# Inverse roots of norms: exponential of minus half the logarithm in place of root and reciprocal

**Trace summary.** The page is one execution under the profiler, slowest core; times in us unless marked ns, Lnnn a source line. Parts: engine busy times, 40 slices in busy tenths (PEclk is TensorE's granted clock), DMA queues, the critical chain, the costliest instruction groups (busy, mean ns, idle before and its releaser), DMA issues. The chain is left out here.

```text
span 3608.5 us, 37604 instructions
## 1 busy us (share of the span) xinstructions
PE 3242.2 (90%) x14416; PEld 2277.8 (63%) x14416; DVE 1563.1 (43%) x2659; ACT 797.8 (22%) x1760; POOL 856.7 (24%) x528
## 2 busy tenths in 40 slices
PE   6979999969999798999998799958789889789997
PEld 5848767734444585776666344426567667578886
DVE  4574712331111566476645011134677522465552
ACT  3362211021111245322222111111222111211100
POOL 4314122310000430401003100013344322244342
PEclk9989999989999898999999899978889889999998
DMA  3242222138887120132232788842101121112221
GB/s 145 74 195 78 86 82 82 64 134 321 322 324 279 70 94 24 47 117 100 99 123 94 266 322 324 322 159 84 62 25 47 49 94 70 70 50 91 94 85 55
DMA packets 50374, 471.17 MB, mean 131 GB/s; under 512 B 5712, under 2 KB 6096, under 8 KB 26512
## 3 DMA queue, kind: packets, MB, share of 16 engines
q1 hardware_dynamic: 26784, 378.70, 28.9%
q0 software_dynamic: 20816, 76.03, 5.3%
q10 hardware_dynamic: 2592, 13.93, 1.0%
HBM read 507.70 MB, written 63.70 MB: 158 GB/s over the span
## 5 line engine op out<-in xcount | busy, mean ns | idle before, releaser
L597 PE MATMUL bank<-B,ring 128*128 128x256 f32 x4336 | 957.8, 381 | 36.3 <-PEq L2111 10.0
L597 PEld LDWEIGHTS bank<-B,ring 128*128 128x128 f32 x4336 | 828.2, 191 | 163.3 <-issue 47.8
L1888 PE MATMUL bank<-ring,B 128*128 128x512 f32 x1024 | 452.2, 600 | 1.8 <-issue 1.6
L581 POOL TENSOR_TENSOR ring<-ring 128x1024 f32<-128x1024 f32 x58 | 148.7, 2563 | 1278.6 <-DMA ring<-in_w_static 360.1
L725 ACT ACTIVATE B<-bank 128x256 f32<-128x256 f32 x356 | 136.1, 384 | 1009.3 <-PE bank L597 983.3
L597 PE MATMUL bank<-XT,ring 128*128 128x256 f32 x1344 | 310.7, 386 | 43.5 <-PEq L813 28.7
L1888 PEld LDWEIGHTS bank<-ring,B 128*128 128x128 f32 x1024 | 193.9, 192 | 237.8 <-issue 235.6
L597 PEld LDWEIGHTS bank<-XT,ring 128*128 128x128 f32 x1344 | 260.1, 194 | 85.9 <-issue 49.9
L506 PE MATMUL bank<-B,ring 128*128 128x512 f32 x704 | 307.3, 596 | 2.0 <-issue 2.0
L1958 DVE TENSOR_TENSOR B<-B,bank 128x512 f32<-128x512 f32 x46 | 31.6, 687 | 492.2 <-PE bank L1888 480.1
L506 PEld LDWEIGHTS bank<-B,ring 128*128 128x128 f32 x704 | 134.5, 191 | 164.4 <-issue 163.5
(11 more groups left out here) (478 smaller groups left out, 4059.3 us busy)
## 6 DMA issues: line engine op xcount, KB each, us to landing
ring<-in_w_expert SPq DMA_DIRECT2D x96, 2048.0 KB, 8.9
ring<-in_w_static SPq DMA_DIRECT2D x79, 2048.0 KB, 7.7
B<-in_w_expert SPq DMA_DIRECT2D x42, 2048.0 KB
slots_y<-B POOLq DMA_DIRECT2D x53, 512.0 KB, 27.0
B<-slots_x POOLq DMA_DIRECT2D x46, 512.0 KB
slots_x<-B POOLq DMA_DIRECT2D x23, 512.0 KB, 15.9
ring<-s_tables SPq DMA_DIRECT2D x4, 2048.0 KB, 8.5
s_tables<-tmp POOLq DMA_DIRECT2D x8, 512.0 KB, 3.8
```

Source lines behind the costliest of these rows:

```text
L581: pool.tensor_tensor(s(0), w(1, 0), w(1, 1), ALU.add).then_inc(made.up(), 1)
L597: ins = pe.matmul(out, left, right, start=start and k == 0, stop=k == 3, skip_group_check=not start)
L1888: ins = pe.matmul(bank[:, :], xbT[q % 2][:, k, :], slot[:, k, :], start=k == 0, stop=k == KT - 1)
```

**Timings so far.**

| what | value |
|---|---|
| profiled execution: time, span | 3610.05 us, 3608.5 us |
| PE (TensorE matmul) busy | 3242.2 us, 90% of the span |
| DVE busy | 1563.1 us, 43% |
| ACT busy | 797.8 us, 22% |
| POOL (GpSimd) busy | 856.7 us, 24% |
| granted TensorE clock, mean | 0.941 |
| reciprocals of head norms, L1107, x16 | 53.6 us, 3351 ns each |
| reciprocals of rms norms, L2078, x4 | 13.4 us, 3353 ns each |
| reciprocals after routing and experts, L1598 and L1765, x2 each | 6.7 us each pair, 3353 ns each |

**Computes.**

```python
def layer_norm(x, g, b):
    mu = mean(x); var = mean(square(x - mu))
    return (x - mu) * rsqrt(var + 1e-5) * g + b        # after the mixing and after the experts, each layer

def rms_norm(x, g):
    return x * rsqrt(mean(x * x) + 1e-6) * g           # four times in the last block

# in diff_attention, for each of 8 heads (128 wide), before the output projection
o = o * rsqrt(mean(square(o)) + 1e-5) * subln_g * (1 - lam_init)
```

**Change tried.** Each root on ACT becomes a logarithm on ACT, followed on ACT by an exponential with the scale -0.5, and the reciprocal on DVE goes. In the head norms four logarithms come before four exponentials. An exponential of one column that stood behind the root in the routing stage (L1551) goes too.

```diff
 # conv_and_memory_inputs, ACT
-                        act.activation(sq[:, h, :], sq[:, h, :], ACT.Sqrt).then_inc(m.tally("roots").up(), 1)
+                        act.activation(sq[:, h, :], sq[:, h, :], ACT.Ln).then_inc(m.tally("logarithms").up(), 1)
+                    for h in range(4 * (n - 1), 4 * n):
+                        act.wait_ge(*m.tally("logarithms").at(h + 1))
+                        act.activation(sq[:, h, :], sq[:, h, :], ACT.Exp, scale=-0.5).then_inc(m.tally("roots").up(), 1)
 # the same, DVE
-                    dve.reciprocal(sq[:, h, :], sq[:, h, :]).then_inc(m.tally("dve_step").up(), 1)
-                    dve.wait_ge(*m.tally("dve_step").last())
 # norm_and_route, ACT
-            act.activation(m.T[0], bk.bank(("var", l))[:, :], ACT.Sqrt, bias=m.small[:, LAYER_EPS]).then_inc(bk.free_sem(("var", l)), 1)
-            act.activation(m.v[:, 40:41], m.small[:, LAYER_EPS], ACT.Exp)
+            act.activation(m.T[0], bk.bank(("var", l))[:, :], ACT.Ln, bias=m.small[:, LAYER_EPS]).then_inc(bk.free_sem(("var", l)), 1)
+            act.wait_ge(*bk.read_done(("var", l)))
+            act.activation(rstd, m.T[0], ACT.Exp, scale=-0.5).then_inc(m.tally("reciprocals").up(), 1)
 # the same, DVE
-            dve.wait_ge(*bk.read_done(("var", l)))
-            dve.reciprocal(rstd, m.T[0]).then_inc(m.tally("reciprocals").up(), 1)
 # CombineAndNorm (after the experts): the same edit as in norm_and_route, without the one-column exponential
...
 # MeanSquare.take_root (four times in the last block), ACT
-        act.activation(self.root, bk.bank(key)[:, :], ACT.Sqrt, bias=self.m.small[:, CHANNEL_EPS]).then_inc(bk.free_sem(key), 1)
+        act.activation(self.root, bk.bank(key)[:, :], ACT.Ln, bias=self.m.small[:, CHANNEL_EPS]).then_inc(bk.free_sem(key), 1)
+        act.wait_ge(*bk.read_done(key))
+        act.activation(self.rstd, self.root, ACT.Exp, scale=-0.5).then_inc(self.ready.up(), 1)
 # MeanSquare.invert, DVE
-        dve.wait_ge(*self.m.banks.read_done(("ms", self.tag)))
-        dve.reciprocal(self.rstd, self.root).then_inc(self.ready.up(), 1)
```

More of the change, by code:

```diff
@@ L1763, in normalise @@
         dve.memset(m.v[:, 41:42], 0.0).then_inc(bk.free_sem(("mean2", l)), 1)
-        dve.wait_ge(*bk.read_done(("var2", l)))
-        dve.reciprocal(self.rstd, m.T[0]).then_inc(m.tally("reciprocals").up(), 1)
         dve.wait_ge(*m.tally("reciprocals").at(1))
@@ L1802, in scale @@
         act.wait_ge(*bk.made(("var2", l)))
-        act.activation(m.T[0], bk.bank(("var2", l))[:, :], ACT.Sqrt, bias=m.small[:, LAYER_EPS]).then_inc(bk.free_sem(("var2", l)), 1)
+        act.activation(m.T[0], bk.bank(("var2", l))[:, :], ACT.Ln, bias=m.small[:, LAYER_EPS]).then_inc(bk.free_sem(("var2", l)), 1)
+        act.wait_ge(*bk.read_done(("var2", l)))
+        act.activation(self.rstd, m.T[0], ACT.Exp, scale=-0.5).then_inc(m.tally("reciprocals").up(), 1)
         for k in self.act_tiles:
```

**Effect.** Run time stayed within half a per cent, down by 0.31%.

The changed kernel takes 3600.0 us and the kernel before, beside it, 3611.81 us (medians of 12 runs each; the runs of before lie between 3601.05 and 3629.61 us, all but one of after between 3592.2 and 3603.26 us). One run of the changed kernel took 11006.51 us at a granted clock of 0.405 and one of the first experiment's kernel 3686.06 us at 0.912; the medians count them, the ratios and intervals leave both out. The ratio is 0.9969, 95% interval 0.9956 to 0.9983: faster by 0.31%, about 11 us. The profiled execution took 3600.09 us, with a span of 3598.5 us and a mean granted TensorE clock of 0.94.

The account below looks back on a forecast made before the run. TensorE was taken to bound the kernel on average but to wait in six norms. With table switching, 8.7 us (norms), 2 us (softmax loads) and 1 or 2 us more made about 12 us: 3594 us, range 3583 to 3600 us.

Parts of the forecast that it names:

- Six norms exposed, 1.45 us each: Two norms after the experts, four in the last block: TensorE waits for them; 8.7 us saved with table switching.
- A table switch between logarithm and exponential: At each changed norm on ACT: the pair likely loads a table in between, costing 1.28 us more.
- Head norms worth nothing: Convolution stage: little expected from sixteen reciprocals, 53.6 us of DVE, beside an unbroken row of products.
- the rival: Convolution stage: table switches make ACT empty banks late, TensorE stalls, norms' gain eaten; 3610 us, no chance of its own given.
- Routing norms have slack: Routing stage: DVE waits for the router's product, which does not read the inverse root, so two reciprocals have slack.
- the traffic beside GpSimd: Less of it, together with a shorter standstill, may give 1 or 2 us more; no place named.
- Three softmax loads gone, 0.7 us each: Before softmax on ACT, right after a product: norms leave the exponential's table behind, so three loads go; 2 us.
- The sum of about 12 us: Whole kernel: total gain expected if logarithm and exponential switch tables at each norm.
- Its 19 us without a switch: Whole kernel: total gain if one table serves both functions, with 2.73 us per norm and 16.4 us for six.

Follow-up runs that it names:

- the first experiment: Against the kernel before, only the two norms after the experts and the four in the last block changed: 3606.73 us against 3609.89 us, ratio 0.9983.

**Why the prediction had the right gain and too low a time.**

The main cause of the measured 0.31% is the serial chain of the six norms (one after each layer's experts, four in the last block) for whose tiles TensorE waits, or behind the last one the kernel's output. In the trace a 3.35 us reciprocal on DVE gave way to a 1.28 us table load and a 0.63 us exponential on ACT, and from the first activation to the first multiplication each took 2.66 us in place of 4.11 us: 1.45 us, six times, 8.7 us. The forecast time missed by its base, the time of the unchanged kernel, which was taken 5.5 us too low.

- Six norms exposed, 1.45 us each: right. TensorE's standstill after the first layer's experts went from 10.42 to 8.98 us, that ahead of the last block's mixer from 9.99 to 8.54 us. Behind two of the six what waits is the next norm's sum (12.76 to 11.31 us and 6.91 to 5.46 us), and behind the last no product follows. With these six norms alone changed the kernel took 0.9983 of its time before (interval 0.9971 to 0.9995), about 6 us less; 8.7 us, or 0.24%, lies in that interval.
- A table switch between logarithm and exponential, argued from a Sigmoid that loaded a table right behind a Tanh, as if loads came function by function: right in what it foretold, in part by luck in its reason. The trace has a load ahead of every logarithm (or row of four) and another ahead of every exponential (or row of four). But that Tanh, which had a 1.28 us load of its own before, ran without one behind the new exponential, so one table does serve two functions; why logarithm and exponential did not share one, no run shows. The Trainium skill, on its page "ScalarE: Activation LUTs", section "Table sets: the hidden batching unit", counts one load for ln and then exp, since one set holds both functions; this kernel's four norms of the last block show four loads for the logarithms and four for the exponentials, so here the pair costs two, and the measurement decides. With an exponential in the logarithm's place in five of the norms (no inverse root is then computed) the load between vanished, the mixer's products waited 7.26 us in place of 8.54, and the kernel took 0.9949 of the time before (interval 0.9933 to 0.9964).
- Head norms worth nothing: right. With these alone changed DVE had 27 us less to do in the first layer's convolution stage, and the stage's products took 104.09 us in place of 104.08; the kernel's ratio was 1.0002 (0.9991 to 1.0013). Nor did the rival come about that the table loads among these products make ACT empty banks late. Only from the stage's last product to the next stage's first the standstill fell, from 1.11 to 0.94 us.
- Routing norms have slack: right for the 1.45 us themselves, since DVE waited 1.94 us in place of 0.49 us for the router's product. Behind it the choice of experts got 0.7 us shorter per layer: from the router's first product to the first product of the ranks (the tokens' places in their expert's row) it took 17.92 to 17.95 us in both layers of the two traces with these norms changed, and 18.66 to 18.69 us in both layers of the three traces without. One DVE step there took 0.68 us beside GpSimd's multiplications and 0.17 us after their end, the traffic beside GpSimd that the prediction named; for the other 0.22 us no run shows the reason. The traces have the gain at the experts' first product too, 43.31 to 43.63 us behind the router's first in place of 43.85 to 44.95 us. It is smaller in the first layer of the full change, where the rank products took 1.12 us at a granted clock of 0.50 in place of 0.66 us at 1.00. These two norms were not timed alone.
- Three softmax loads gone, 0.7 us each: right, 0.69 to 0.70 us in the trace, 2.1 us in all, and TensorE's waits for these activations fell from 5.3 to 3.2 us.
- The sum of about 12 us: right, by 3611.81 - 3600.0 = 11.8 us between the medians, and 11 us by the ratio. With an interval of 6 to 16 us, so close a hit is partly luck. The terms are borne out by the traces: 8.7 us of norms, 2.1 us of softmax loads and, where the prediction had put 1 or 2 us without working them out, 1.4 us behind the two routing norms. Its 19 us without a switch are 19.4 to 20.4 us by its own terms.
- The base, and with it the time of 3594 us and the range of 3583 to 3600 us: this step failed. The 12 us were taken from 3606.29 us, a median of three runs, though these three lay 8.1 us apart and the profiled execution took 3610.05 us. Over 12 runs, those three among them, the same kernel's median is 3611.81 us, and over 23 runs beside the experiments 3609.89 us. The base was 5.5 us too low, and so the time came out 6 us above the forecast, at the very upper edge of the range. The range held the uncertainty of the gain and none of the base, although the unchanged kernel's runs spread over 3598.8 to 3629.61 us, more than twice the gain.

Times spread so even where nothing was changed. From the first product to the convolution stage's first sum of squares the code is the same in both kernels. The view by stretches of it (columns as the page's engines: length, busy us of PE, PEld, DVE, ACT, POOL, granted clock, DMA share, GB/s), before and after:

```profile
28.70:299.70 271.00, 247.79 (x1169) 199.18 (x1170) 165.52 (x355) 122.94 (x329) 103.62 (x63) 0.95 0.29 108
```

```profile
28.70:305.30 276.60, 256.34 (x1168) 204.62 (x1169) 165.70 (x355) 122.94 (x329) 103.72 (x63) 0.92 0.28 105
```

With equal work on DVE, ACT and POOL, it took 5.6 us longer after, at a granted clock of 0.92 in place of 0.95. In the second layer, from the first product behind the norm to the first sum of squares, it was the other way round: 276.10 us at 0.91 before, 268.00 us at 0.95 after, of which the softmax load that is gone makes 0.7 us. So the profiled executions' 10 us between the spans must not be read as a sum of steps; the steps are read where each lies.

The sum of what the traces show as steps, 6 x 1.45 + 3 x 0.69 + 2 x 0.72 = 12.2 us, is within the measured interval of the full change (0.17% to 0.44%, 6 to 16 us). The two parts timed alone, 0.17% and none, add up to less than the full 0.31%. The intervals are too wide to say by times whether the routing stage holds the rest; that it gives 0.7 us per layer is shown by the traces alone.

**What to carry to other kernels.**

Count a slow operation only where another engine stands still for it: of the 24 reciprocals taken away here, the sixteen of the head norms gave nothing that the time shows, and the six on the path gave 8.7 us of the 12.2 us that the traces show. Before two functions are put in a row on ACT, look in the trace for loads between neighbouring functions, and then at the pair itself, as one pair shared a table here (exponential and Tanh) and another did not (logarithm and exponential). A load between them lies on the path even where the load ahead of the first one is hidden. Where the gain is a third of a per cent, time the kernel before often enough that its median is surer than the gain, and put the base's spread into the range.

**What the runs showed of the hardware.**

- The reciprocal of 128x512 float32 on DVE takes 3.35 us, nearly five times the head norms' multiplication of the same shape behind it (0.69 us); logarithm, root and exponential on ACT take 0.62 to 0.69 us each.
- A switch of tables on the path cost 1.28 us here, the load's own duration, and nothing visible beside it: the exponential began 0.02 us after the load ended (2433.54 + 1.28 to 2434.84).
- A table can serve more than one function: behind an exponential the Tanh of the last block ran without the 1.28 us load that it had in the kernel before.
- One DVE step of 128x16 in the routing stage took 0.68 us beside GpSimd's multiplications (all six stretches in the three traces) and 0.17 to 0.18 us after their end (all four in the two others).
- The granted clock over the same 270 us of unchanged work was between 0.92 and 0.95 from one execution to the next, and the stretch took 271.0 us at the higher and 276.6 us at the lower.
